# A hybrid decoder layer on eight cores: a depthwise conv's third matmul cut to 14 of 16 phases, and a small tap sum spread over four column groups

## The diff under test

In `conv` the three matmuls of a group are issued in the order 0, 2, 1, and matmul 2 streams 14 of each channel's 16 phases (112 columns for 128) into the same 14 phases of the result. In `sample_conv` eight matmuls of 512 columns become sixteen of 256, four at a time in column groups of 32 of the array, so that the four quarters of the channels lie in four groups of partitions. VectorE adds the bias in four instructions of 256 columns instead of one of 1024, into a new tile `tS4` (in space that the conv output takes later), and SyncE copies the four parts into `tS` with four DMAs.

```diff
+        tS4 = at("tS4", r3 + 20480, [128, 256], F32)
...
-                    for d in range(3):
-                        ins = pe.matmul(out=bk[:, g * 128:(g + 1) * 128],
+                    for d in (0, 2, 1):
+                        n = 14 if d == 2 else PH
+                        ins = pe.matmul(out=bk[:, g * 128:(g + 1) * 128].rearrange("p (c f) -> p c f", f=PH)[:, :, 0:n],
                                         lhsT=XT[:, c2 % 2, 8 * q + g, 16 - d:16 - d + NBK],
-                                        rhs=T[:, i % 2, g, :, 16 * d:16 * d + 16],
-                                        start=(d == 0), stop=(d == 2))
+                                        rhs=T[:, i % 2, g, :, 16 * d:16 * d + n],
+                                        start=(d == 0), stop=(d == 1))
...
-                bk = pairs.take(pe, "sc", dve_sc, 1)
+                bk = pairs.take(pe, "sc", dve_sc, 4)
...
-                for half in range(2):
-                    for g in range(4):
-                        ins = pe.matmul(out=bk[0:NS, half * 512:(half + 1) * 512], lhsT=sel[0:120, g, :],
-                                        rhs=prod[:, g, half * 512:(half + 1) * 512], start=(g == 0), stop=(g == 3))
+                for g in range(4):
+                    for j in range(4):
+                        ins = pe.matmul(out=bk[32 * j:32 * j + NS, 0:256], lhsT=sel[0:120, g, :],
+                                        rhs=prod[:, g, 256 * j:256 * (j + 1)], start=(g == 0), stop=(g == 3))
...
-                    dve.wait_ge(dve_sc, 1)
+                    dve.wait_ge(dve_sc, 4)
+                if i == 10:
+                    dve.wait_ge(d_ts, 64)
...
-                dve.wait_ge(pool_ws, 1)
-                dve.tensor_tensor(out=tS[:], in0=pairs.of["sc"][0:NS, :], in1=cbB[0:NS, :], op=ALU.add).then_inc(dve_sc, 1)
+                for j in range(4):
+                    q = slice(32 * j, 32 * j + NS)
+                    dve.tensor_tensor(out=tS4[q, :], in0=pairs.of["sc"][q, 0:256], in1=cbB[q, 256 * j:256 * (j + 1)],
+                                      op=ALU.add).then_inc(dve_sc, 1)
...
+                dve.wait_ge(d_ts, 64)
                 dve.tensor_tensor(out=w30B[:], in0=w30B[:], in1=tS[:], op=ALU.add).then_inc(dve_lt, 1)
...
+            sp.wait_ge(pool_ws, 1)
+            sp.wait_ge(dve_sc, 4)
+            for j in range(4):
+                sp.dma_start(out=tS[:, 256 * j:256 * j + 256], in_=tS4[32 * j:32 * j + NS, :]).then_inc(d_ts, 16)
             for c2 in range(4):
                 transpose_conv_in(c2, 0)
```

More of the change, by code:

```diff
@@ L238, in build_program @@
         d_as = sem("d_as")
+        d_ts = sem("d_ts")
         d_vs = sem("d_vs")
```

## What the kernel has to compute

```python
z = h @ w_in
a_val, a_gl, a_gate, b_u, b_v, b_gate = jnp.split(z, ...)
a_in = a_val * jax.nn.sigmoid(a_gl)
a_seq = jnp.concatenate([conv_buf, a_in], axis=1)      # 30 earlier rows, then the new ones
a_conv = _depthwise_conv_valid(a_seq, conv_w, conv_b)  # 31 taps, each channel by itself, + bias
a_out = jax.nn.silu(_layernorm(a_conv, a_ln_g, a_ln_b)) * jax.nn.silu(a_gate)
...
b_out = b_u * gated * jax.nn.silu(b_gate)
y = x + jnp.concatenate([a_out, b_out], axis=-1) @ w_out
```

## Where the time went without the edit

| | |
|---|---|
| time, median of 3 runs | 521.71 us (521.70 to 521.81) |
| profiled execution, span of the slowest core | 519.9 us (cores: 518.1 to 519.9) |
| TensorE matmul busy | 506.3 us, 97% of the span |
| VectorE busy | 301.4 us, 58% |
| ScalarE busy | 176.7 us, 34% |
| TensorE share of the chain that ended last | 87% |
| mean granted TensorE clock, of full speed | 0.996 to 0.998 |
| idle time of TensorE put down to waits | 6.1 us, the longest wait 2.2 us, at the start |

### Its profile

One profiled execution on the slowest core, in us unless ns is written; L12 is line 12 of the kernel. 1 busy time (PEld: TensorE's weight loads), 2 busy tenths in 40 slices (PEclk: granted clock), 3 DMA queues, 4 the chain that ended last, 5 costly groups with the idle time before them and its releaser, 6 DMA issues.

```text
span 519.9 us, 9209 instructions; the slowest of 8 cores (518.1 to 519.9 us)
## 1 busy us (share of the span) xinstructions
PE 506.3 (97%) x3331; PEld 288.7 (56%) x3331; DVE 301.4 (58%) x635; ACT 176.7 (34%) x257; POOL 90.9 (17%) x121
## 2 busy tenths in 40 slices
PE   8899999999999999999999999999999999999994
PEld 3688545667767767655544455455454444444443
DVE  2445326124585599867588897766675233335443
ACT  4678632111111111145234655547451111111212
POOL 2105210017044070031122200020000000000000
PEclk9999999999999999999999999999999999999999
DMA  8997969608244273460011669999332644435632
GB/s 231 328 323 171 214 172 155 151 13 143 42 83 83 32 118 48 58 107 11 2 52 30 97 98 158 117 140 139 45 58 66 190 142 150 130 124 161 195 136 81
DMA packets 49679, 62.32 MB, mean 120 GB/s; under 512 B 35995, under 2 KB 36363, under 8 KB 49091
## 3 DMA queue, kind: packets, MB, share of 16 engines
q1 hardware_dynamic: 43715, 45.19, 33.9%
q0 software_dynamic: 5632, 16.25, 21.6%
q10 hardware_dynamic: 288, 0.29, 0.2%
HBM read 60.16 MB, written 11.13 MB: 137 GB/s over the span
## 4 chain that ended last, share of the span: by engine, by line
PE 87%; DVE 4%; DMA 3%; issue 2%; POOL 1%; ACT 1%; SPq 0%; DVEq 0%; POOLq 0%; ACTq 0%
PE pp L367 29%; PE pp L412 21%; PE pp L522 20%; PE pp L451 8%; PE pp L425 4%; DMA s_xf<-x 3%; DVE s_smv L933 1%; PE pp L476 1%; PE pp L351 1%; PE pp L534 1%; DVE s_sml L946 1%; POOL s_sml L1255 1%; PE pp L405 0%; PE pp L486 0%; PE pp L505 0%
## 5 line engine op out<-in xcount | busy, mean ns | idle before, releaser
L367 PE MATMUL pp<-s_xT,s_ring 128*128 128x512 bf16 (+2 forms) x1088 | 174.9, 317 | 2.6 <-DVE s_ring L858 1.2
L367 PEld LDWEIGHTS pp<-s_xT,s_ring 128*128 128x128 bf16 x1088 | 92.6, 97 | 79.6 <-issue 3.9
L412 PE MATMUL pp<-s_ring,s_xT 128*128 128x512 bf16 x384 | 85.0, 379 | 0.0
L412 PEld LDWEIGHTS pp<-s_ring,s_xT 128*128 128x128 bf16 x384 | 54.7, 145 | 25.7
L649 ACT ACTIVATE s_th<-pp 128x512 f32<-128x512 f32 x32 | 19.2, 600 | 110.6 <-PE pp L412 110.6
L522 PE MATMUL pp<-s_WO,s_mixA 128*128 128x512 bf16 x240 | 56.7, 379 | 0.0
L522 PE MATMUL pp<-s_WO,s_mixB 128*128 128x512 bf16 x240 | 56.7, 379 | 0.0
L889 DVE SCALAR_TENSOR_TENSOR s_X<-s_th,pp 128x256 bf16<-128x256 f32 x64 | 24.0, 416 | 50.2 <-ACT s_th L649 49.9
L748 ACT ACTIVATE s_yjunk<-s_yb 128x1024 bf16<-128x1024 f32 (+1 forms) x16 | 16.9, 1057 | 89.7 <-DVE s_yb L1077 89.7
L903 DVE TENSOR_SCALAR s_T<-s_Wl,s_M 128x384 bf16<-128x384 bf16 x128 | 42.2, 404 | 0.0
L1281 POOL TENSOR_SCALAR s_rowsf<-s_X 32x2048 f32<-32x2048 bf16 x6 | 32.2, 5372 | 49.3 <-DVE s_aS L884 49.1
(11 more groups left out here) (136 smaller groups left out, 516.8 us busy)
## 6 DMA issues: line engine op xcount, KB each, us to landing
s_xf<-x SPq DMA_DIRECT2D x16, 512.0 KB, 17.0
s_ring<-w_in POOLq DMA_DIRECT2D x16, 512.0 KB, 7.6
s_yb<-x SPq DMA_DIRECT2D x16, 512.0 KB, 4.9
y<-s_yb SPq DMA_DIRECT2D x15, 512.0 KB, 3.8
s_wst<-w_in SPq DMA_DIRECT2D x4, 1024.0 KB, 17.8
s_WO<-w_out POOLq DMA_DIRECT2D x8, 512.0 KB, 7.9
s_vW<-w_in POOLq DMA_DIRECT2D x4, 512.0 KB, 9.4
s_st<-st SPq DMA_DIRECT2D x4, 480.0 KB, 14.0
```

Of the source, the lines that this page charges most:

```text
L367: ins = pe.matmul(out=bk[:, j * 512:j * 512 + n], lhsT=ring[:, s, k, j * 128:(j + 1) * 128], rhs=xT[:, k, col:col + n], start=(k == 0), st ...
L412: ins = pe.matmul(out=bk[:, j * 512:(j + 1) * 512], lhsT=xT[:, k, 2 * u + j:SEQ:PH], rhs=w, start=(k == 0), stop=(k == 7))
```

## Expected

The prediction took TensorE to bound the kernel, busy for 97% of the span; 0.9 us from the conv and 1.38 us from the sums made 2.3 us, 521.71 to 519.4, stated as 519.5 us, range 518.9 to 520.5.

## Measured

New time over old: 0.9956, so close to no change.

| | before | after |
|---|---|---|
| time, median (lowest to highest) | 521.81 us (521.70 to 522.39), 5 runs | 519.48 us (519.00 to 520.61), 5 runs |
| ratio, 95% interval | | 0.9956 (0.9946 to 0.9967) |
| the same in us, worked out on 521.81 | | 2.3 less (1.7 to 2.8) |
| profiled execution, span of the slowest core | 519.9 us | 519.1 us (that execution's own time: 520.61 us) |
| TensorE matmul busy | 506.3 us | 503.5 us |

The profiled execution of after is the longest of its five.

What follows compares the result with a forecast made beforehand.

Steps and rivals of the forecast that it cites:

- Columns, not weights, pace the third matmul: Conv: loading 128x128 weights does not set the pace, so 112 columns take 49 ns for 56, saving 0.9 us over 128.
- Runs of 14 elements with a stride at half the rate: Conv, strongest rival: third matmul takes 98 ns for 56, time 525.7 us; chance of slower by over 0.2% 0.03.
- the order 0, 2, 1 moves nothing: Conv: issuing a group's three matmuls in the order 0, 2, 1 has no effect on the time.
- Four sums at once: Sample sums: four streams in column groups take four steps of 0.11 us, 0.44 us for 1.82, so 1.38 us go.
- Nothing given back: After the sums: VectorE's four additions (perhaps 1.5 us) and the four copies lie off the path; later stages may return a little.
- The two terms: Conv 0.9 us and sample sums 1.38 us, together 2.3 us saved, 521.71 to 519.4 us.

## Review

### Why the prediction was right

- **The cause.** TensorE is the engine that the kernel waits for from the gate stage's end on, and both edits shorten its stream. The time fell by 2.3 us (1.7 to 2.8; 521.81 to 519.48). Of that the traces place 1.27 us in the samples' sums (1.82 to 0.55 us of TensorE) and 0.86 us in the conv (16 calls of 1.29 us for 1.34). Another 0.4 us that nobody forecast lies in SyncE's waits at the very end. Each edit alone was made and timed: the conv's alone gave a ratio of 0.9988 (0.9979 to 0.9997), the samples' alone 0.9968 (0.9956 to 0.9981), the two together 0.9956 (0.9946 to 0.9967).
- **Columns, not weights, pace the third matmul: held.** Cut from 128 to 112 columns, it was put at 49 ns for 56 and came out at 49. Cut to 16 columns, with taps left out, it takes 26 ns, so the weight load or whatever else sets the floor does not bind at 112. The forecast had only bounded that floor, by 33 ns. The Trainium skill, page "TensorE: Matmul & The Clock Gate", section "Wait — 56ns, not 53.3ns?", puts the smallest distance between matmul starts at about 25 ns; the 26 ns here agree.
- **Runs of 14 elements with a stride at half the rate: fell.** This was the strongest way to a slower kernel, and it asked for 98 ns for the third matmul; 49 ns were measured. That the order 0, 2, 1 moves nothing was never tried by itself, but matmuls at 56 ns and 49 ns add up to the call's 1.29 us and leave no room for a price.
- **Four sums at once: held, mis-sized by 0.1 us.** The sums were to take four steps of 0.11 us, 0.44 in all, for 1.82 us, so 1.38 us were to go; 1.27 went. The 1.82 us ran to the next stage's first matmul and so held one thing more, about 0.1 us for the change from weights of 16 columns to weights of 128. That 0.1 us is still there afterwards, which makes 0.55. It can be read beforehand in the v projection of the kernel before, where the last step of the samples starts at 255.79 and the next matmul at 256.00. The Trainium skill, page "TensorEngine Tiling (Array Packing)", section "Key Properties", says that a change of tiling mode drains the array. The traces agree: 0.09 to 0.10 us stand at nearly every change between weights of 16 and of 128 columns, and none between conv and v matmuls, both with 128. No run took the change out by itself.
- **It is the side by side that pays, not the shorter matmuls: shown.** The same sixteen matmuls of 256 columns in one column group took 1.84 us again, and that kernel had a ratio of 0.9978 (0.9969 to 0.9987), above the whole change's interval.
- **Nothing given back: held.** VectorE's four additions were put at 1.5 us and took 1.76, but 1.38 us of waiting for ScalarE still followed. The copies were issued 17 us ahead of the transposes behind them. From the conv input's start to the output projection's the kernel with the samples' edit alone took 314.1 us, with neither edit 314.2 or more.
- **What the sum leaves, and what was luck.** The two terms were forecast at 2.3 us and came to 2.1. The 0.4 us at the end were no part of the forecast: from the last output transfer's landing to the last instruction it is 1.10 us on every core of the three kernels without the four copies and 0.70 on every core of the three with them, and why is open. The kernel with the samples' edit alone and the one with the sums in one column group also came out 0.4 and 0.3 us faster than their shorter TensorE stretches, as this part would have it. With it the traces give 2.5 us, within the interval of the measured 2.3. The start adds scatter: on the eight cores of one execution the sums began between 82.6 and 84.1 us before, and between 82.8 and 85.2 after. So the mechanism of both terms was right, but that 519.5 us forecast met 519.48 measured to the digit is partly luck.

### What to carry to other kernels

When one engine sets the pace over hundreds of microseconds, a saving of a few nanoseconds per instruction reaches the end, and can be priced from the distance between starts in the timeline, never from a matmul's recorded duration (219 ns where 56 were paid). Look for structural zeros at the edge of a banded operand: columns that add nothing still cost their time down to the floor, here 26 ns. Where the result has 16 rows, put four independent column blocks in four column groups; and when a gap at the edge of a stage is part of the "before" figure, put it in the "after" figure too. Compare the stretch behind the last matmul as well: an edit far from it can move it, here by 0.4 us.

### What the runs showed of the hardware

- Matmuls with 128x128 weights step at 56 ns for 128 columns, 49 for 112 and 26 for 16, though output and taps are read and written in runs of 14 or 2 elements with a stride; all 8 cores ran at a granted clock of 0.993 to 0.999 in the profiled executions.
- Four streams of 256 columns in four column groups step together at 0.11 us; in one group the sixteen take 1.84 us, the extra 0.1 us at the end included.
- A change of the weights from 128 columns to 16 or back costs 0.09 to 0.10 us of TensorE. It stands at 12 or 13 of the 14 such changes on each core of the kernel before, and also between 252.53 and 254.35 us in the v stage of the changed kernel, where eight matmuls take 1.82 us for 1.73.
- Between the landing of the last output transfer and the last instruction, SyncE's closing waits take 1.10 us in three kernels and 0.70 in the three with four more copies in its queue, on all 8 cores each. The cause is open.
- A single VectorE addition of 16x1024 takes 1.21 us, four of 16x256 take 1.76 us, 0.44 each. Reading all four from the same 16 partitions, with the results still going to four places, changes nothing (1.75).
